# The recurrent layer's output projection as seven quarter-block products per weight slot, its weight sums on GpSimd

**Profiler page.** The page is one execution under the profiler, slowest core; times in us unless marked ns, Lnnn a source line. Parts: engine busy times, 40 slices in busy tenths (PEclk is TensorE's granted clock), DMA queues, the critical chain, the costliest instruction groups (busy, mean ns, idle before and its releaser), DMA issues.

```text
span 1779.1 us, 25654 instructions
## 1 busy us (share of the span) xinstructions
PE 1719.1 (97%) x10381; PEld 1062.2 (60%) x10382; DVE 714.1 (40%) x1307; ACT 264.1 (15%) x564; POOL 133.3 (7%) x188
## 2 busy tenths in 40 slices
PE   9999999999999998989999999999999999999998
PEld 6557533333333333333333333797999998899987
DVE  2665412212212121221212122665777545768743
ACT  1145201101101010101101011214111001511100
POOL 4016200000000001001010010200100000010000
PEclk9999999999999999999999999999999999999999
DMA  9988999979999999999999999741344543545440
GB/s 317 355 299 304 413 416 429 398 320 428 430 427 429 429 427 429 429 427 429 429 427 428 429 428 424 258 150 48 116 168 147 186 143 121 199 151 182 166 166 24
DMA packets 98612, 548.13 MB, mean 308 GB/s; under 512 B 6034, under 2 KB 16482, under 8 KB 71826
## 3 DMA queue, kind: packets, MB, share of 16 engines
q1 hardware_dynamic: 98402, 546.93, 76.6%
q10 hardware_dynamic: 144, 0.26, 0.0%
HBM read 546.12 MB, written 1.05 MB: 308 GB/s over the span
## 4 chain that ended last, share of the span: by engine, by line
PE 69%; DMA 28%; ACT 1%; DVE 1%; POOL 0%; SPq 0%; issue 0%; DVEq 0%; POOLq 0%; ACTq 0%
DMA ring<-in_exp_w 28%; PE ps L1340 14%; PE ps L1650 11%; PE ps L1679 6%; PE ps L1720 5%; PE ps L1394 5%; PE ps L1495 4%; PE ps L1421 3%; PE ps L994 2%; PE ps L972 2%; PE ps L1749 2%; PE ps L1221 1%; PE ps L1300 1%; PE ps L1313 1%; PE ps L1774 1%; PE ps L1583 1%
## 5 line engine op out<-in xcount | busy, mean ns | idle before, releaser
L1340 PE MATMUL ps<-ring,sq 128*64 128x512 f32 x2112 | 475.9, 595 | 45.3 <-DMA ring<-in_exp_w 44.7
L1340 PEld LDWEIGHTS ps<-ring,sq 128*64 128x64 f32 x2112 | 146.7, 137 | 350.5 <-issue 252.8
L1394 PE MATMUL ps<-arena,hn 128*64 128x512 f32 x1056 | 233.9, 595 | 0.0
L2479 DVE TENSOR_SCALAR hn<-ps 128x512 f32<-128x512 f32 x33 | 22.8, 692 | 345.4 <-PE ps L1340 345.4
L2406 DVE TENSOR_SCALAR sq<-arena,rstd 128x64 f32<-128x64 f32 x68 | 19.5, 330 | 338.2 <-PE ps L1340 337.5
L1394 PEld LDWEIGHTS ps<-arena,hn 128*64 128x64 f32 x1056 | 72.8, 137 | 137.6 <-issue 137.4
L1898 ACT ACTIVATE sq<-hn 128x512 f32<-128x512 f32 x33 | 20.8, 629 | 532.8 <-DVE hn L2479 532.8
L1650 PE MATMUL ps<-arena 128*128 128x136 f32 (+1 forms) x768 | 90.0, 277 | 0.0
L1650 PEld LDWEIGHTS ps<-arena 128*128 128x128 f32 x768 | 88.6, 191 | 0.0
L1794 ACT ACTIVATE arena<-ps 128x512 f32<-128x512 f32 (+4 forms) x69 | 33.7, 500 | 280.2 <-PE ps L1679 78.4
L2529 DVE TENSOR_TENSOR arena<-ring 128x1024 f32<-128x1024 f32 x37 | 45.7, 1235 | 65.2 <-PE ps L1679 33.5
(11 more groups left out here) (442 smaller groups left out, 2282.8 us busy)
## 6 DMA issues: line engine op xcount, KB each, us to landing
ring<-in_exp_w SPq DMA_DIRECT2D x123, 2048.0 KB, 22.8
arena<-in_exp_w SPq DMA_DIRECT2D x68, 2048.0 KB, 21.4
ring<-in_mlp_w_up SPq DMA_DIRECT2D x16, 2048.0 KB, 7.5
ring<-in_mlp_w_down SPq DMA_DIRECT2D x16, 2048.0 KB, 7.8
ring<-in_ada_w SPq DMA_DIRECT2D x8, 2048.0 KB, 8.7
ring<-in_sb_w_qkv SPq DMA_DIRECT2D x6, 2048.0 KB, 14.0
ring<-in_ada_w SPq DMA_DIRECT2D x8, 1024.0 KB, 10.8
ring<-in_lru_w_in SPq DMA_DIRECT2D x4, 2048.0 KB, 8.3
```

Source lines behind the costliest of these rows:

```text
L1340: last = mm(bank(2 + part)[64 * h:64 * h + 64, :], lhs, w[:, k % 2, at:at + 512], start=False, stop=(k == C - 1))
L1394: last = mm(bank(3)[64 * h:64 * h + 64, :], m.aT[:, q, 64 * half:64 * half + 64], w[:, q, 512 * h:512 * h + 512], start=(half == 0 and q = ...
```

**Old kernel.**

| | before |
|---|---|
| median of 3 runs | 1781.57 us (1779.8 to 1781.78) |
| the profiled execution, its own time | 1781.21 us |
| its span in the trace | 1779.1 us |
| TensorE busy | 1719.1 us (97%) |
| VectorE busy | 714.1 us (40%) |
| ScalarE busy | 264.1 us (15%) |
| GpSimd busy | 133.3 us (7%) |
| VectorE busy in 1546 to 1554 us of the span | 7.79 of 8.00 us |
| VectorE busy in 1554 to 1561 us | 3.95 of 7.00 us |
| TensorE busy in 1546 to 1590 us | 44.00 of 44.00 us, granted clock 1.00 |

**Reference program.**

```python
def rglru_mixer(x, w_in, conv_w, conv_b, w_rg, b_rg, w_ig, b_ig, lam, w_out):
    b, t_len, _ = x.shape
    gate_in, rec_in = jnp.split(x @ w_in, 2, axis=-1)
    gate = jax.nn.gelu(gate_in)
    ...
    _, h = lax.associative_scan(_lru_combine, (a, bt), axis=1)
    y = h.astype(x.dtype) * gate
    return y @ w_out

def sq_relu_mlp(x, w_up, w_down):
    hdn = jax.nn.relu(x @ w_up)
    return (hdn * hdn) @ w_down

def second_block(...):
    ...
            h = h + rglru_mixer(hn, ...)
        hn = rms_norm_2(h, norm_mlp[i])
        h = h + sq_relu_mlp(hn, mlp_w_up[i], mlp_w_down[i])
```

**Modification.** Each slot's product is split into quarter blocks: two halves of the tokens (128 each), two halves of the input features, two halves of the slot's outputs. Seven products of such blocks (of sums and differences of them, too) stand in place of eight, in the form that the up projection has. A product is 8 matmuls with 128 tokens. The sums of the inputs (`lsum`) are made by VectorE, those of the weights (`wsum`) by GpSimd: the first slot's as soon as the slot is loaded, the second's after VectorE has finished `y`. VectorE puts the seven products together into `xT` with 11 additions per slot (`lout_outputs`), the first product of each slot being copied out by ScalarE. The first slot's additions and the weight sums of the up projection's first set stand ahead of the second slot's additions in VectorE's program; those weight sums overwrite `wsum` of the first slot and now wait for its last product. A helper semaphore is renamed, with no effect on order. Left out of the diff are constants of that kind.

```diff
 QKV_SETS = 5
-FIRST_SET = (QKV_SETS + 1, QKV_SETS + 1 + UP_SETS)
+LOUT_SET = QKV_SETS + 1 + UP_SETS
+FIRST_SET = (QKV_SETS + 1, LOUT_SET + 2)
 WO_ADDS = 7 * QKV_SETS
-FIRST_ADDS = (WO_ADDS + 11, WO_ADDS + 11 + 7 * UP_SETS)
-FIRST_SUMS = (QKV_SETS + 1, QKV_SETS + 1 + 2 * UP_SETS)
+LOUT_ADDS = WO_ADDS + 11 + 7 * UP_SETS
+FIRST_ADDS = (WO_ADDS + 11, LOUT_ADDS + 22)
+LOUT_SUMS = QKV_SETS + 1 + 2 * UP_SETS
+FIRST_SUMS = (QKV_SETS + 1, LOUT_SUMS)
 WO_PRODUCTS = tuple(DOWN_PRODUCTS[n] for n in (0, 2, 4, 5, 1, 3, 6))
 WO_BANK = (4, 5, 0, 1, 2, 3, 6)
+LOUT_ORDER = ((0, 0), (0, 1), (1, 0)) + tuple((0, j) for j in range(2, 7)) + tuple((1, j) for j in range(1, 7))
+LOUT_BANK = ((0, 1, 3, 4, 5, 6, 7), (2, 0, 3, 1, 5, 4, 6))
+def lout_done(slot, j):
+    return 7 * LOUT_SET + LOUT_ORDER.index((slot, j)) + 1
 WO_DENSE_BANK = (7, 4, 5, 6)
...
         return "chunk_done", N_GIN1 - 1 + 4 * (c - 1)
     if kind == "wo" and c == 0:
         return "up_done", 7 * FIRST_SET[0]
-    first = {"qkv": N_QKV, "wo": N_WO - 4, "lin": N_LIN, "lout": N_LOUT}[kind]
+    if kind == "lout":
+        return "up_done", lout_done(c, 6)
...
+        self.lsum = self.u.rearrange("p c t -> p (c t)")[:, 0:16 * P].rearrange("p (i k t) -> p i k t", i=4, k=4)
+        self.lparts = self.r.rearrange("p c t -> p (c t)")[:, 0:8 * P].rearrange("p (i m t) -> p i m t", i=4, m=2)
...
-    for number in (1, 2, 3):
-        sum_squares(number, C)
+    sum_squares(1, C)
+    sum_squares(2, C)
+    for freed in (B_DOWN0 + 6, B_DOWN0 + 7):
+        done, value = b_freed(freed)
+        pool.wait_ge(s[done], value)
+    for slot in range(2):
+        r, amount = B_AT[B_LOUT + slot]
+        pool.wait_ge(s.loaded[r], amount)
+        if slot == 1:
+            pool.wait_ge(s["lru_y"], C)
+        w = m.ring[:, r, :].rearrange("p (f k h n) -> p f k h n", f=2, k=4, h=2)
+        t1, t2, t3, t4 = (m.wsum[:, slot, i] for i in range(4))
+        g.tensor_tensor(t3, w[:, 1, :, 1], w[:, 0, :, 1], ALU.subtract).then_inc(s["lout_summed"], 1)
+        link(g.tensor_tensor(t1, w[:, 0, :, 1], w[:, 0, :, 0], ALU.subtract))
+        link(g.tensor_tensor(t2, w[:, 1, :, 1], t1, ALU.subtract))
+        g.tensor_tensor(t4, t2, w[:, 1, :, 0], ALU.subtract).then_inc(s["lout_summed"], 1)
+    sum_squares(3, C)
...
         for j, (tokens, weights) in enumerate(UP_PRODUCTS):
+            if layer == 1 and n == 0 and j == 0:
+                pe.wait_ge(s["up_act"], LOUT_SET + 2)
+                pe.wait_ge(s["up_dve"], LOUT_ADDS + 11 + 4)
...
     pe.wait_ge(s["r_ready"], 16)
-    w = b_slot(B_LOUT)
-    for kh in range(2):
-        for q in range(4):
-            for k in range(4 * kh, 4 * kh + 4):
-                if q == 0:
-                    pe.wait_ge(s["lru_y"], k + 1)
-                last = mm(bank(q)[:, META:TT], w[:, k, P * q:P * q + P], m.hs[:, k, META:TT],
-                          start=(k == 0), stop=(k == C - 1))
-            if kh == 1:
-                last.then_inc(s["chunk_done"], 1)
-    dense(4, B_LOUT + 1, m.hs, lo=META)
+    def lout_product(slot, j):
+        _, half, cols = halves_of(1)
+        tokens, weights = WO_PRODUCTS[j]
+        w = b_slot(B_LOUT + slot)
+        for f in range(2):
+            for k in range(4):
+                if tokens[0] == "sum":
+                    x = m.lsum[:, tokens[1], k, :]
+                else:
+                    x = m.hs[:, 4 * tokens[2] + k, cols[tokens[1]]]
+                last = mm(bank(LOUT_BANK[slot][j])[:, half * f:half * f + half],
+                          weights_of(weights, w, m.wsum[:, slot], k)[:, P * f:P * f + P], x,
+                          start=(k == 0), stop=(k == 3))
+        last.then_inc(s["up_done"], 1)
+    pe.wait_ge(s["lru_y"], 4)
+    lout_product(0, 0)
+    pe.wait_ge(s["lout_summed"], 1)
+    pe.wait_ge(s["h_summed"], 4 * 3 + 1)
+    lout_product(0, 1)
+    lout_product(1, 0)
+    pe.wait_ge(s["lru_y"], C)
+    pe.wait_ge(s["chunk_dve"], 48)
+    lout_product(0, 2)
+    pe.wait_ge(s["lout_summed"], 2)
+    lout_product(0, 3)
+    pe.wait_ge(s["h_summed"], 4 * 3 + 3)
+    lout_product(0, 4)
+    lout_product(0, 5)
+    pe.wait_ge(s["h_summed"], 4 * 3 + 4)
+    lout_product(0, 6)
+    pe.wait_ge(s["up_act"], LOUT_SET + 1)
+    pe.wait_ge(s["lout_summed"], 3)
+    lout_product(1, 1)
+    pe.wait_ge(s["up_dve"], LOUT_ADDS + 2)
+    lout_product(1, 2)
+    pe.wait_ge(s["lout_summed"], 4)
+    pe.wait_ge(s["up_dve"], LOUT_ADDS + 4)
+    lout_product(1, 3)
+    lout_product(1, 4)
+    pe.wait_ge(s["up_dve"], LOUT_ADDS + 6)
+    lout_product(1, 5)
+    pe.wait_ge(s["up_dve"], LOUT_ADDS + 10)
+    lout_product(1, 6)
     for n in range(UP_SETS):
         up_set(1, 3, n)
...
-    squares(3, "chunk_dve", 48)
+    for slot in range(2):
+        act.wait_ge(s["up_done"], lout_done(slot, 0))
+        copy(m.lparts[:, slot], m.product(LOUT_BANK[slot][0], P), "up_act")
+    for slot in range(2):
+        for h, done in ((0, 6), (1, 11)):
+            chunks = range(4 * slot + 2 * h, 4 * slot + 2 * h + 2)
+            squares(3, "up_dve", LOUT_ADDS + 11 * slot + done, chunks, 0)
     hidden(1, 3)
...
-    def residual(n0, done, gain, lo=0):
-        for n in range(C):
-            dve.wait_ge(s["chunk_done"], n0 + n + 1)
-            v.tensor_tensor(m.xT[:, n, lo:TT], bank(n)[:, lo:TT], m.xT[:, n, lo:TT], ALU.add).then_inc(s["chunk_dve"], 1)
-            dve.wait_ge(s["chunk_dve"], done + n + 1)
-            v.tensor_scalar(m.hn[:, n, lo:TT], m.xT[:, n, lo:TT], col(gain + n), None,
-                            ALU.mult).then_inc(s["b_h_ready"], 1)
...
     def mlp_sums(layer, n, q):
         up = (B_UP0, B_UP1)[layer]
-        before = up + n - 2 if n >= 2 else (B_WO, B_QKV + 5)[n] if layer == 0 else None
+        before = up + n - 2 if n >= 2 else (B_WO, B_QKV + 5)[n] if layer == 0 else B_LOUT + n
         weight_sums(up + n, before, n, q)
...
+    def lout_input_sums(q):
+        _, _, cols = halves_of(1)
+        x = [[m.hs[:, 4 * f:4 * f + 4, cols[t]] for f in range(2)] for t in range(2)]
+        s1, s2, s3, s4 = (m.lsum[:, i] for i in range(4))
+        dve.wait_ge(s["lru_y"], (4, C)[q])
+        if q == 0:
+            v.tensor_tensor(s3, x[0][0], x[1][0], ALU.subtract).then_inc(s["h_summed"], 1)
+        else:
+            v.tensor_tensor(s1, x[1][0], x[1][1], ALU.add).then_inc(s["h_summed"], 1)
+            dve.wait_ge(s["h_summed"], 4 * 3 + 2)
+            v.tensor_tensor(s2, s1, x[0][0], ALU.subtract).then_inc(s["h_summed"], 1)
+            dve.wait_ge(s["h_summed"], 4 * 3 + 3)
+            v.tensor_tensor(s4, x[0][1], s2, ALU.subtract).then_inc(s["h_summed"], 1)
+    def lout_outputs(slot):
+        _, half, cols = halves_of(1)
+        base = LOUT_ADDS + 11 * slot
+        y = [[m.xT[:, 4 * slot + 2 * h:4 * slot + 2 * h + 2, cols[t]] for h in range(2)] for t in range(2)]
+        p7, p2, p4, p6, p5, p3 = (m.product(LOUT_BANK[slot][j], half) for j in range(1, 7))
+        part1, part2, part3 = (m.lparts[:, i] for i in (slot, 2, 3))
+        def put(out, a, b, after, op=ALU.add):
+            if after:
+                dve.wait_ge(s["up_dve"], base + after)
+            v.tensor_tensor(out, a, b, op).then_inc(s["up_dve"], 1)
+        def product(j):
+            dve.wait_ge(s["up_done"], lout_done(slot, j))
+        def scaled_rows(h, done):
+            dve.wait_ge(s["up_dve"], base + done)
+            for n in (4 * slot + 2 * h, 4 * slot + 2 * h + 1):
+                v.tensor_scalar(m.hn[:, n, META:TT], m.xT[:, n, META:TT], col(PC_NMLP + C + n), None,
+                                ALU.mult).then_inc(s["b_h_ready"], 1)
+        dve.wait_ge(s["up_act"], LOUT_SET + slot + 1)
+        put(y[0][0], part1, y[0][0], 0)
+        product(2)
+        put(y[0][0], p2, y[0][0], 1)
+        product(4)
+        put(part2, p6, part1, 0)
+        put(part3, p7, part2, 3)
+        put(y[1][0], part3, y[1][0], 4)
+        put(y[1][0], y[1][0], p4, 5, ALU.subtract)
+        put(y[0][1], part2, y[0][1], 0)
+        put(y[1][1], part3, y[1][1], 0)
+        product(5)
+        put(y[0][1], p5, y[0][1], 7)
+        put(y[1][1], p5, y[1][1], 8)
+        scaled_rows(0, 6)
+        product(6)
+        put(y[0][1], p3, y[0][1], 9)
+        scaled_rows(1, 11)
...
     gelu(first, 1)
     gated(first, 4)
+    lout_input_sums(0)
     gate_input(6)
...
         gelu(c, c - 2)
         gated(c, 1)
+    lout_input_sums(1)
+    lout_outputs(0)
     for q in range(3):
         mlp_sums(1, 0, q)
-    residual(N_LOUT, 48, PC_NMLP + C, META)
-    input_sums(1, 3, 3)
+    lout_outputs(1)
+    input_sums(1, 3, 4)
     for n in range(UP_SETS):
         up_set(1, 3, n)
     for q in range(3):
```

More of the change, by code:

```diff
@@ L105 @@
 M_SH1, M_SC1, M_G1, M_SH2, M_SC2, M_G2 = 0, 8, 16, 24, 32, 40
-N_QKV, N_WO, N_LIN, N_GIN, N_GATE, N_LOUT = 0, 4, 8, 16, 17, 40
+N_QKV, N_WO, N_LIN, N_GIN, N_GATE = 0, 4, 8, 16, 17
 N_GIN1 = N_GATE + 16
+Z_TURNS = 9
 UNITS = 12
@@ L195, in b_freed @@
         return "up_done", 7 * FIRST_SET[0]
```

(18 more changed lines are left out.)

**After the run.** Change in run time: +0.24%.

| | before | after |
|---|---|---|
| median | 1780.29 us (17 runs, 1779.80 to 1781.78) | 1784.63 us (17 runs, 1783.49 to 1785.95) |
| ratio | | 1.0024, 95% interval 1.0017 to 1.0030 |
| span of the profiled execution | 1779.1 us | 1783.7 us |
| TensorE starts the projection / the first up set | 1545.43 / 1573.13 us | 1545.60 / 1573.25 us |
| TensorE starts the up projection's norm sum | 1582.06 us | 1586.14 us |

The kernel is slower by 4.3 us. The last two lines give the same difference, 4.1 us: 0.2 us of it is there when the projection starts, the rest is lost between there and the norm sum (two matmuls inside the up projection's first set, which add up the squares of the residual), and TensorE wins or loses nothing behind it.

The account below looks back on a forecast made before the run. The prediction took TensorE to bound this stretch, from the projection's first product to the up projection. Its terms, -2.8 + 0.3 + 0.3 + 0.8 = -1.4 us, gave 1780.2 us, range 1778.4 to 1784.0.

Parts of the forecast that it names:

- Two slots in the new form: Projection on TensorE: seven products take 12.5 us, two slots 25.0 in place of 27.9 us, removing 2.8 us.
- A tie: Projection's first slot: VectorE finishes y about when TensorE asks for it at 1550.8 us; a wait of 0 to 0.5 us.
- contention is covered by slack: Second slot's weight sums on GpSimd: done at 1561 us undisturbed, needed about 1563.5; some microseconds added roughly use up the slack.
- a wait of 0.7 us: Start of up projection: VectorE enters hn about 2.5 us after the last product, one up product covers 1.8 us.
- Sum, -2.8 + 1.4 = -1.4 us: Whole kernel: saving of 2.8 us against 0.3, 0.3 and 0.8 us given back, net -1.4 us.
- The strongest way to the other side: Both slots' GpSimd sums stretched half again beside VectorE: TensorE waits 6 us and more, 1785.5 us; slower by over 0.2%: 0.12.

**Why the prediction was wrong.**

The prediction was 1780.2 us, a little faster, with a range of 1778.4 to 1784.0, and the chance given to slower by over 0.2% was 0.12. The kernel took 1784.63 us against 1780.29, ratio 1.0024.

**The main cause** is that GpSimd's four weight sums for the second slot block VectorE's short operations one by one. With those four sums left out, and all else of the change in place, the kernel took 1779.87 us against 1780.51 before, and TensorE reached the norm sum inside the up projection's first set, behind which it won or lost nothing, 5.2 us earlier than with them. Each VectorE operation with two operands in SBUF that met one of them stood until the GpSimd operation in front of it had ended: 2.73, 2.72, 2.57 and 1.15 us for work of 0.69, 0.69, 0.42 and 0.42, together 6.95 us. VectorE would have had 2.64 us of idle time to absorb it. The remaining 4.3 us passed to the second slot's additions and to `hn`, the scaled residual that the up projection reads (complete at 1577.2 us, and at 1573.0 without the four sums), and from there to TensorE, which waited 2.2 us ahead of the up projection's first product and 2.0 us ahead of its second.

Point by point, as the prediction put it:

- *Two slots in the new form cost 25.0 in place of 27.9 us, which saves 2.8.* Right but for 0.2 us. The 27.9 runs to the end of the last matmul, the 25.0 from start to start; from start to start the two slots took 27.7 us before, so 2.7 us were to be saved. TensorE ran the new products in 25.3 us (1545.60 to 1570.89 with the blocking sums left out), 0.2 of it at the step below.
- *A tie where TensorE asks for the second half of y, a wait of 0 to 0.5 us.* Right: the fourth product starts about 0.2 us late. Another 0.2 us was lost at the start, where the prediction had nothing.
- *GpSimd's last sum is due at 1561, needed at 1563.5, so contention is covered by slack.* This is the step that failed. GpSimd was not late: it ended at 1562.0, TensorE asked for its sums at 1563.7 and never waited for them. The prediction saw a VectorE sum take 1.10 in place of 0.68 us beside a GpSimd operation, read it as a toll that stretches GpSimd's sums by some microseconds, and left a few tenths of a microsecond in its sum. It is a wait for the rest of one whole operation, and here it cost 5.2 us up to the norm sum. In the row that the prediction read, GpSimd's operation was 256 elements wide, 0.73 us where nothing disturbs it and 1.11 there; the new ones are 1024 wide, 2.35 us undisturbed and 2.4 to 2.8 there. Most of the price falls on the engine with the short operations, which was the one that TensorE waits for next. With GpSimd's operations cut in halves, three such VectorE operations took 4.8 in place of 8.0 us.
- *VectorE enters hn late enough for a wait of 0.7 us at the up projection.* The sum has 0.8 us for it; without the four sums it was 1.1. There the first two products of the up set took 4.64 us from start to start of the third, and 3.57 before the change: 0.4 us went into `hn`, and 0.65 into an input sum that VectorE makes from it, which the prediction does not name. GpSimd's sum of squares has a part in both. Beside it two of VectorE's weight sums take 1.63 in place of 1.22 us, and two input sums 1.18 and 1.10 in place of 0.68, where before the change only one of them was slowed.
- *Sum, -2.8 + 1.4 = -1.4 us.* Without the blocked operations the norm sum came 1.1 us earlier than before the change, and the kernel's median was 0.6 us lower, with an interval that reaches from 0.14% faster to 0.04% slower. All terms but one held to 0.3 us.
- *The strongest way to the other side: contention stretches GpSimd's sums, TensorE waits 6 us and more, 1785.5 us.* The time was near, the path wrong in part, so the near number is partly luck: the engine that came late was VectorE. The first slot's sums, named there too, did little. GpSimd's first of them took 2.35 us, and VectorE's products of 1.29 us beside them took 1.9 to 3.3, but the first half of y came only 0.2 us late: before the change VectorE stood idle there for 0.5 to 1.6 us at a time, for ScalarE and TensorE.
- *Not in the prediction:* TensorE's clock. After waits of 2.2 and 2.0 us with one product between them, the granted clock was 0.50 for a little over 3 us. With those waits filled by idle matmuls it stayed at 1.00, and the kernel took 1783.82 us; the norm sum came 1.0 us earlier. So of the 5.2 us, 4.2 remain with the clock kept up, and 1.0 is the clock.

Giving the sums to GpSimd, and not to VectorE, saved VectorE 4.9 us of its own work and cost it 7.0 us of standing. With the second slot's sums on VectorE the kernel took 1781.45 us, ratio 1.0007 (0.9997 to 1.0016), which is no measurable change from before, and 3.2 us better than on GpSimd. What none of these runs tried is another place for GpSimd's second sums, for example ahead of the end of y, where VectorE's scans would be beside them.

**What to carry to other kernels.**

Before work is moved from VectorE to GpSimd, list the VectorE operations with two SBUF operands that run in the same stretch, and charge each of them the remaining length of one GpSimd operation, in place of a share of the total. Long GpSimd operations beside short VectorE operations that TensorE waits for are a bad pairing: here operations of 0.4 to 0.7 us lost up to 2.15 us each. GpSimd work is better placed beside operations that read PSUM, which lost nothing here, or where VectorE waits for something else anyway. Add what the clock takes when the new waits fall close together.

**What the runs showed of the hardware.**

- **Blocking goes by whole operations.** A VectorE sum of 0.69 us took 2.73 beside GpSimd operations of 1024 elements and 1.65 beside those of 512. The Trainium skill says so of the port pair that the two engines share ("SBUF — State Buffer", section "SBUF: two separate sides"): a lock that the one that starts first holds for the whole instruction, and that concerns VectorE operations with two SBUF inputs (against a GpSimd operation that reads SBUF) and those in a two-port mode. The traces agree on the whole instruction and on the two inputs: operations with one operand in PSUM took their 0.42 us beside a running GpSimd operation. Two inputs are not the only case in the traces either: a scaling into `hn`, with one tensor from SBUF, took 0.81 us (from 1575.41) in place of 0.35 beside a GpSimd sum of squares that ended at 1576.1. Whether it ran in such a mode, no trace shows.
- **It strikes GpSimd as well, by the length of VectorE's operations.** A 1024-element subtraction took 2.35 us undisturbed, 2.80 between VectorE operations of 0.69 us, and 3.29 to 3.41 among VectorE's products of 1.29 us (the first slot's sums).
- **The clock.** Two waits of 2.2 and 2.0 us with 2 us of matmuls between them brought the granted clock to its lower level, as did waits of 1.6 and 2.0 us in the run with halved operations (0.53 from 1577 to 1580 us). One long wait of 2.0 us, with one of 0.4 us behind the next product, did not (the run with the second slot's sums on VectorE).
